# The final norm's row is loaded one unit of gathers later, and the last core gathers for all 80 rows of tile 1

## The chip, the cores and the metric

The kernel runs on all 8 cores of one Trainium2 chip. The cores don't talk to each other: each works on its own tokens, and rows that several cores need are computed by each of them. The metric is the device time in microseconds (us) of the slowest core; lower is better. A profiled execution also gives every core's span, from its first to its last instruction.

## What is computed

One step of a two-layer decoder trunk on 256 prompt tokens and 8 x 4 sample tokens, model width 1024, all in fp32:

```python
x = x + mixer_a(rmsnorm(x), ...)                 # gated MLP with a spatial mix
x = x + peer(rmsnorm(x), ..., u_0, v_0)          # layer 0
kv = rmsnorm(x) @ w_kv                           # one shared K/V
x = x + mixer_b(rmsnorm(x), kv, ...)             # dilated windows, 12 heads
x = x + peer(rmsnorm(x), ..., u_1, v_1)          # layer 1
return rmsnorm(x, final_norm), ...
```

`peer` is the costly part. Each token has 8 heads; each head scores 2 x 128 half keys, takes the best 16 of the 16 x 16 best pairs, and gets 16 of 16384 experts:

```python
expert = e1 * 128 + e2
a = einsum('td,thkd->thk', h, u_tab[expert])
coef = softmax(top_s) * gelu(a)
y = einsum('thk,thkd->td', coef, v_tab[expert])
```

A row of u and its row of v lie side by side in HBM, 8192 bytes together. A token takes 8 x 16 = 128 such rows.

## The kernel before

**Tiles and units.** Each core holds 208 token rows for layer 0: tile 0 of 128 rows, and tile 1 of 80 rows (B0). Their peer work is cut into *units* (UNITS). Units 0 to 7 are tile 0, one head each, partitions being tokens. Units 8 to 12 are tile 1: 16 tokens x 8 heads on the 128 partitions. U1 = 13 is the first unit of layer 1: units 13 to 16 hold 64 rows x 2 heads each, for the tokens that this core owns. A unit has 16 gathers (TOP), so there are 272 in all; a gather brings one expert row of 8192 bytes to each of 128 partitions.

**One gather's way.** GpSimd (pool) issues the indirect DMA (line 474) into one of 8 ring slots. VectorE takes the dot product of the u half with the normed row (line 1428), ScalarE makes gelu, times the gate, and a scaled diagonal (lines 1079, 1081, 1087), and TensorE adds the v half by a product with that diagonal (line 678) and counts `values_done`. Gather n waits for `values_done` to reach n - 7, as it writes over the slot of gather n - 8.

**Routing.** VectorE turns a unit's scores into expert numbers in four parts laid between the dots. For units 0 and U1 nothing runs beside it, and the first eight numbers are given out early: they raise `half_ready`, the other eight `idx_ready` (line 1407). In layer 1 VectorE makes hq, the normed and gained row of which all dots of layer 1 are taken, right after them (line 1598, raising `hq_ready`); it reads the gain of layer 1 from the tile `grow`.

**The tile `grow`.** It holds one gain row on all partitions, 512 KB as loaded, and is filled three times by GpSimd's queue: for layer 0, for layer 1 (line 439) and for the final norm (line 449). The third load may start only once hq is made, and its row is read at the very end (line 1613, after a wait for `gain_swapped` at 32).

**Between the layers.** At u == U1, ahead of that unit's gathers, GpSimd loads layer 1's gain, clears a tile, saves keys and values (lines 442 to 446), waits for `hq_ready` (448) and loads the final row (449). Engines run their instructions in order, so the gathers of unit 13 stand behind all of that. The attention's tiles share the memory of the ring's slots; they are read before unit 13's scores can be made.

**Rows that are not needed.** `core_constants` works out for each core which rows of tile 1 anybody needs (`needed`): its own rows, and those whose keys and values its own queries read. For other rows the table `skip` adds OFF = 128 to the half key numbers, so the expert number is out of bounds and the gather moves no data for that partition; `spx`, with which TensorE spreads the tile's normed rows over the heads, has zeros for them. The host reads keys and values of each token from some core that has them. Cores 4 to 6 are built like the last one (core 7): 77 of 80 rows needed, 15 own rows in layer 1; core 0 has 76 and 50, core 3 has 32 and 58, core 1 none and 64.

Of the kernel before, what the change touches and what calls it, by code (L numbers as in the profile page):

```python
# [29 lines left out]
NCORES = 8  # L30
# [66 lines left out]
def slot(n):  # L97

    return 15 if n % S == S - 1 and n < LAST_SLOT else (n + 1) % S
# [12 lines left out]
U1 = PH + NBLOCK  # L112
# [66 lines left out]
def build(nc, i, o):  # L179
    with ExitStack() as ctx:  # L180
# [28 lines left out]
        def places(r):  # L209
            return ring[:, r, :] if r < MIXER else late[:, r - MIXER, :]  # L210
# [130 lines left out]
        def used(n):  # L341

            name = [x for x, _ in STREAM if FIRST_BLOCK[x] <= n][-1]
            b = n - FIRST_BLOCK[name]
            return {"w_in_v": (v_full, b + 1) if b % 2 else (v_half, b // 2 + 1),
                    "w_in_u": (u_full, 2 * b + 2), "w_out": (out_full, b + 1), "peer_q0": (q_full, QUERY_ORDER.index(2 * b + 1) + 1),
                    "w_k": (k_full, AC + 2 * b + 2), "w_q": (bq_full, 2 * b + 2), "w_v": (val_full, 2 + b + 1),
                    "w_o": (x2_full, b + 1), "peer_q1": (q1_full, b // 2 + 1) if b % 2 else (q1_half, b // 2 + 1)}[name]
# [8 lines left out]
        def landing(n):  # L357

            return landed[PLACE_OF[n]], 16 * PLACE_OF[:n + 1].count(PLACE_OF[n])
# [48 lines left out]
        @block.gpsimd  # L408
        def _(pool):
            pool.memset(ones[:], 1.0).then_inc(ones_set, 1)  # L410
            pool.dma_start(ident[:], i["ident"]).then_inc(ident_loaded, 16)

            pool.wait_ge(*landing(1))
            for t, s in ((wsX, "wsX"), (ws1, "ws1"), (maskX, "maskX"), (mask1, "mask1")):
                pool.dma_start(t[:], i[s]).then_inc(mix_loaded, 16)
            pool.dma_start(vgain[:], i["vgain"].partition_broadcast(P)).then_inc(mix_loaded, 16)
            pool.wait_ge(*landing(5))
            pool.dma_start(bs[:], i["bs"].partition_broadcast(P)).then_inc(mix_loaded, 16)
            pool.dma_start(grow[:], i["grow"][0].partition_broadcast(P)).then_inc(rows_loaded, 16)
            for t, s in ((skT, "skT"), (iota, "iota"), (twin, "twin"), (slopes, "slopes"), (spx, "spx"), (sel64, "sel64"), (skip, "skip"),  # L420
                         (own_row, "own_row")):
                pool.dma_start(t[:], i[s]).then_inc(consts_loaded, 16)

            pool.wait_ge(v_full, 8)
            for m, p0, r0, rn in PIECES:
                pool.dma_start(xr[p0:p0 + rn, m, :], i["x_rows"][r0:r0 + rn]).then_inc(rows_loaded, 16)

            pool.wait_ge(v_ready, 2)
            pool.dma_start(o["av_x"], v[:, 0, :]).then_inc(av_saved, 16)
            pool.dma_start(o["av_w"], v[0:NW, 1, :]).then_inc(av_saved, 16)  # L430
            limit = pool.to_reg(NEXP - 1)
            for u in range(NU):
                layer = UNITS[u][0]
                if u == U1:

                    pool.wait_ge(values_done, U1 * TOP)

                    pool.wait_ge(h_ready, 2)
                    pool.dma_start(grow[:], i["grow"][1].partition_broadcast(P)).then_inc(gain_swapped, 16)
                    pool.memset(Qd[:], 0.0).then_inc(queries_cleared, 1)  # L440
                    pool.wait_ge(k_moved, AC + 1)
                    pool.dma_start(o["kT"][:, :, 0:T0 - SHIFT], kT[:, :, SHIFT:T0]).then_inc(kv_saved, 16)
                    pool.dma_start(o["kT"][:, :, T0 - SHIFT:T0], kT[:, :, 0:SHIFT]).then_inc(kv_saved, 16)
                    pool.wait_ge(val_moved, 4)
                    for m, p0, r0, rn in PIECES:
                        pool.dma_start(o["v"][r0:r0 + rn], vrow[p0:p0 + rn, m, :]).then_inc(kv_saved, 16)

                    pool.wait_ge(hq_ready, 1)
                    pool.dma_start(grow[:], i["grow"][2].partition_broadcast(P)).then_inc(gain_swapped, 16)
                if u == U1 - 2:  # L450

                    pool.wait_ge(scores_full, U1)
                    pool.wait_ge(dots_done, (PH + 2) * TOP)
                    pool.memset(aq[:], 0.0).then_inc(queries_cleared, 1)
                for k in range(TOP):
                    n = u * TOP + k

                    if k == 0 and u in (0, U1):
                        pool.wait_ge(half_ready, 1 + (u == U1))
                    elif k in (0, 8):  # L460
                        pool.wait_ge(idx_ready, u + 1)
                    if n < S - 1:

                        pool.wait_ge(*used(FIRST_BLOCK["w_out"] + n + 1))
                    if n == S - 1:

                        pool.wait_ge(out_full, FC // 2)
                    if n == LAST_SLOT:

                        pool.wait_ge(*used(PLACE_OF.index(0, FIRST_BLOCK["peer_q0"])))  # L470
                    if n >= S:

                        pool.wait_ge(values_done, n - S + 1)
                    pool.indirect_dma_start(places(slot(n)), None, i[f"uv{layer}"],  # L474
                                            bass.IndirectOffsetOnAxis(expert[:, u, k:k + 1], 0),
                                            bounds_check=limit, oob_is_err=False).then_inc(
                                                row_landed[n % S], 16)
# [1176 lines left out]
def positions():  # L1654

    return (np.arange(T0) - SHIFT) % T0


def block_position(n, t):

    turn = 2 * (t % 8) + t // 8
    group = n >= FIRST_GROUP
    return GROUPS[group][0] + GROUPS[group][1] * turn + n - group * FIRST_GROUP


def slot_of(t):

    return t % TB * SLOTS + t // TB


def core_constants(core):

    tok = np.array(core_tokens(core))
    sample = tok < 0
    seq = np.where(sample, 1 + (-1 - tok) // NS, 0)
    at = np.where(sample, (-1 - tok) % NS, tok)
    chunk = np.where(sample, 0, tok // CHUNK)
    same = (seq[:, None] == seq[None, :])
    reads = same & (chunk[:, None] == chunk[None, :]) & (at[:, None] <= at[None, :])
    out = {"maskX": reads[:P, :P], "mask1": reads[P:, P:T0]}  # L1680
    row = np.arange(TV)
    again = (core < LATE) & (row >= P) & ~sample & (chunk == 0)
    late_own = (row >= P - (NPROMPT - SPLIT) // 4) & (row < P)
    own = (row >= Q0) & (row < Q0 + T1) if core < LATE else late_own
    if core < LATE:
        own &= (row >= P - len(EARLY[core][0])) & (row < P + NW + len(EARLY[core][1]))
    q, k = Q0 + np.arange(NQ), positions()
    dist = np.zeros((NQ, NG, T0))
    needed = own[k].copy()
    for g, (w, d) in enumerate(zip(WINDOWS, DILS)):  # L1690
        gap = at[q][:, None] - at[k][None, :]
        ok = same[q][:, k] & (gap >= 0) & (gap % d == 0) & (gap <= w) & ~again[k][None, :]
        needed |= ok[own[q]].any(0)
        dist[slot_of(np.arange(NQ)), g] = np.where(ok, -gap, -1e30)
    out["dist"] = np.concatenate([dist, dist])
    t = np.arange(TB)
    spx, skip = np.zeros((B0, NBLOCK, PH, TB)), np.zeros((P, NU))
    for n in range(NBLOCK):
        p = block_position(n, t)
        spx[p, n, :, t] = needed[p][:, None]  # L1700
        skip[:, PH + n] = np.tile(np.where(needed[p], 0, OFF), PH)
    mine = np.zeros(T1)
    mine[slot_of(np.arange(T1))] = own[q]
    skip[:, U1:] = np.tile(np.where(mine > 0, 0, OFF), 2)[:, None]
    out["spx"], out["skip"], out["own_row"] = spx.reshape(B0, NBLOCK, P), skip, np.tile(mine, 2)[:, None]
    return {n: np.ascontiguousarray(a, dtype=np.float32) for n, a in out.items()}
# [126 lines left out]
```

## Time and profile before

| | us |
|---|---|
| median of 3 runs | 1074.46 |
| lowest, highest | 1071.83, 1074.58 |
| the profiled execution | 1071.25 |
| its span, core 0 (the slowest) | 1069.7 |
| its spans, all cores | 1045.1 to 1069.7 |

In rows of the trace PE is TensorE, PEld its weight loads, DVE VectorE, ACT ScalarE, POOL GpSimd and SP the engine that issues the other DMAs. Times are us from the span's start unless marked ns; L474 is line 474 of the kernel. Brackets at a row's end give the idle time ahead of it and what ended that. PEclk is TensorE's granted clock as a share of full speed. A DMA share is the mean busy share of a core's 16 DMA engines.

### The profile page before, as it was taken

The page shows a single profiled execution, that of the slowest core. Times are in us where ns is not written, and L with a number is a line of the kernel's source. Part 1 is how long each engine was busy: PE and PEld are TensorE (multiplying, and loading weights), DVE is VectorE, ACT ScalarE, POOL GpSimd, SP SyncE. Part 2 cuts the span into 40 slices and gives each one's busy share as a digit, 9 for nine tenths or more (in the row PEclk, how much of TensorE's full clock was granted, in tenths as well). Part 3 has the DMA queues.
Part 4 walks back from the last instruction along what each step waited for, and adds up shares of the span by engine and source line. Part 5 has one row for each costly group of instructions (what it writes and reads, how often), then busy time and mean ns, then how long its engine had stood idle before and what let it go on. Part 6 is the DMA issues. An engine that isn't in the chain of part 4 may idle for free.

```text
span 1069.7 us, 12819 instructions; the slowest of 8 cores (1045.1 to 1069.7 us)
## 1 busy us (share of the span) xinstructions
PE 775.1 (72%) x3446; PEld 369.3 (35%) x3446; DVE 567.7 (53%) x1388; ACT 386.0 (36%) x1097; POOL 330.0 (31%) x307
## 2 busy tenths in 40 slices
PE   6999998477667676756565566898659984765664
PEld 6899652144323232310111011553316641211110
DVE  3632246446455555555555587766532445766454
ACT  3541013433243434342434435445422312444333
POOL 1200004433332433332333335445510004344440
PEclk8999999687766776665656578898967996677667
DMA  8999828999999999999999999999996758999992
GB/s 267 326 313 305 269 89 260 331 330 334 330 331 333 334 339 331 337 335 334 331 334 339 396 378 386 357 396 421 399 339 249 262 186 254 311 332 324 319 343 112
DMA packets 50663, 336.82 MB, mean 315 GB/s; under 512 B 8488, under 2 KB 8536, under 8 KB 10904
## 3 DMA queue, kind: packets, MB, share of 16 engines
q0 software_dynamic: 41344, 274.82, 73.5%
q1 hardware_dynamic: 9248, 61.17, 17.2%
q8 instruction: 29, 0.48, 0.2%
q14 instruction: 42, 0.34, 0.1%
HBM read 352.19 MB, written 2.65 MB: 332 GB/s over the span
## 4 chain that ended last, share of the span: by engine, by line
DMA 47%; PE 28%; DVE 9%; issue 8%; ACT 6%; POOL 1%; DVEq 0%; ACTq 0%; POOLq 0%; SPq 0%
DMA ring<-in_uv,expert 45%; PE ps L678 7%; PE ps L559 5%; DVE ring L1428 4%; PE ps L546 3%; DMA late<-in_uv,expert 2%; ACT diag L1087 1%; PE ps L517 1%; PE ps L776 1%; PE ps L581 1%; PE ps L518 1%; PE ps L519 1%; DMA ring<-in_w_in_v 1%; PE ps L735 1%; ACT coef L1081 1%
## 5 line engine op out<-in xcount | busy, mean ns | idle before, releaser
L678 PE MATMUL ps<-ring,diag 64*64 64x512 f32 (+1 forms) x1472 | 375.9, 843 | 255.3 <-ACT diag L1087 253.0
L474 POOL DMA_INDIRECT ring<-in_uv,expert x256 | 295.5, 1154 | 533.4 <-PE ps L678 401.9
L1428 DVE SCALAR_TENSOR_TENSOR ring<-ring,hrow 128x1024 f32<-128x1024 f32 x128 | 156.6, 1225 | 183.7 <-DMA ring<-in_uv,expert 180.1
L678 PEld LDWEIGHTS ps<-ring,diag 64*64 64x64 f32 (+1 forms) x1472 | 75.6, 168 | 511.0 <-issue 508.9
L1079 ACT ACTIVATE coef<-coef,stat 128x1 f32<-128x1 f32 x128 | 37.6, 294 | 225.2 <-DVE ring L1428 205.1
L1428 DVE SCALAR_TENSOR_TENSOR ring<-ring,hq 128x1024 f32<-128x1024 f32 x64 | 78.0, 1225 | 60.0 <-DMA ring<-in_uv,expert 58.7
L1428 DVE SCALAR_TENSOR_TENSOR ring<-ring,qT 128x1024 f32<-128x1024 f32 x64 | 77.9, 1226 | 55.2 <-DMA ring<-in_uv,expert 48.5
L1079 ACT ACTIVATE coef<-coef 128x1 f32<-128x1 f32 x144 | 29.1, 202 | 179.2 <-DVE ring L1428 177.8
L1081 ACT ACTIVATE coef<-coef,gate 128x1 f32<-128x1 f32 x272 | 80.1, 294 | 26.3 <-ACT coef L1079 1.1
L1087 ACT ACTIVATE diag<-ident,coef 128x128 f32<-128x128 f32 x128 | 51.4, 401 | 18.7 <-ACT coef L1081 0.4
L559 PE MATMUL ps<-ring,uT 128*128 128x512 f32 (+1 forms) x128 | 56.7, 594 | 0.0
L581 PEld LDWEIGHTS ps<-hT,late 128*128 128x128 f32 x224 | 47.6, 248 | 17.9 <-issue 17.4
L581 PE MATMUL ps<-hT,late 128*128 128x208 f32 (+2 forms) x224 | 51.4, 399 | 0.0
L546 PE MATMUL ps<-xT,ring 128*128 128x208 f32 x256 | 47.3, 341 | 0.2 <-ACT uT L1023 0.2
L546 PEld LDWEIGHTS ps<-xT,ring 128*128 128x128 f32 x256 | 44.5, 190 | 0.7 <-issue 0.5
L678 PE MATMUL ps<-late,diag 64*64 64x512 f32 x128 | 29.3, 1000 | 14.1 <-ACT diag L1087 14.0
L1087 ACT ACTIVATE diag<-sel,coef 128x64 f32<-128x64 f32 x80 | 27.8, 348 | 11.8
L517 PE MATMUL ps<-w_hi,xg_hi 128*128 128x512 f32 x64 | 26.2, 409 | 7.3 <-DVE w_lo L1242 7.3
L1079 ACT ACT_TABLE_LOAD x18 | 23.1, 1283 | 22.1 <-DVE ring L1428 21.8
L559 PEld LDWEIGHTS ps<-ring,uT 128*128 128x128 f32 (+1 forms) x128 | 21.2, 170 | 28.6 <-issue 28.6
L1428 DVE SCALAR_TENSOR_TENSOR late<-late,hrow 128x1024 f32<-128x1024 f32 x16 | 19.6, 1225 | 19.9 <-DMA late<-in_uv,expert 19.9
L1242 DVE TENSOR_TENSOR w_lo<-ring,w_hi 128x1024 fp32r<-128x1024 f32 x16 | 19.1, 1223 | 13.7 <-ACT w_hi L978 13.7
(259 smaller groups left out, 877.8 us busy)
## 6 DMA issues: line engine op xcount, KB each, us to landing
late<-in_peer_q SPq DMA_DIRECT2D x13, 1024.0 KB, 11.1
ring<-in_w_in_v SPq DMA_DIRECT2D x8, 1024.0 KB, 22.6
ring<-in_w_in_u SPq DMA_DIRECT2D x8, 1024.0 KB, 31.5
ring<-in_w_out SPq DMA_DIRECT2D x8, 1024.0 KB, 19.9
ring<-in_uv,expert POOLq DMA_INDIRECT x256
ring<-in_peer_q SPq DMA_DIRECT2D x3, 1024.0 KB, 7.0
late<-in_w_k SPq DMA_DIRECT2D x3, 1024.0 KB, 12.1
late<-in_w_v SPq DMA_DIRECT2D x3, 1024.0 KB, 11.5
```

The lines of the kernel that those rows point to most:

```text
L474: pool.indirect_dma_start(places(slot(n)), None, i[f"uv{layer}"], bass.IndirectOffsetOnAxis(expert[:, u, k:k + 1], 0), bounds_check=limit, ...
L517: pe.matmul(out, xg_hi[:, c, rows], w_hi[:, n % 2, cols], start=(c == 0), stop=False)
L518: pe.matmul(out, xg_hi[:, c, rows], w_lo[:, PLACE_OF[n], cols], start=False, stop=False)
L546: last = pe.matmul(ps[:, 4 + f % 2, 0:T0], places(r)[:, at:at + P], hvT[:, c, 0:T0], start=(c == 0), stop=(c == DC - 1))
L559: last = pe.matmul(ps[0:tn, 2 * m + n, :], uT[:, f, t0:t0 + tn], places(r)[:, at:at + 512], start=(f == 0), stop=(f == FC - 1))
L581: last = pe.matmul(ps[:, 4 + j % 2, cols], places(r)[:, at:at + P], hT[:, c, cols], start=(c == 0), stop=(c == DC - 1))
L678: last = pe.matmul(ps[half * HALF:(half + 1) * HALF, to, :], diag[rows, n % DIAGS, cols], places(slot(n))[rows, at:at + 512], start=first, ...
L1079: act.activation(coef[:, n:n + 1], coef[:, n:n + 1], ACT.Gelu_apprx_tanh, scale=norm_scale(u)).then_inc(gelu_done, 1)
L1081: act.activation(coef[:, n:n + 1], coef[:, n:n + 1], ACT.Copy, scale=gate[:, u, n % TOP:n % TOP + 1]).then_inc(coef_ready, 1)
L1087: act.activation(diag[:, n % DIAGS, 0:wide], eye, ACT.Copy, scale=coef[:, n:n + 1]).then_inc(diag_ready, 1)
L1242: dve.tensor_tensor(w_lo[:, PLACE_OF[n], cols], places(PLACE_OF[n])[:, cols], w_hi[:, n % 2, cols], ALU.subtract).then_inc(w_low, 1)
L1428: dve.scalar_tensor_tensor(out=rows, in0=rows, scalar=1.0, in1=h, op0=ALU.mult, op1=ALU.mult, accum_out=coef[:, n:n + 1]).then_inc(dots_do ...
```

## The change

The wait for `hq_ready` and the load of the final row leave the block at u == U1 and get a condition of their own, so that they come ahead of the gathers of unit 14: on GpSimd's queue they are moved past the 16 gathers of unit 13, and past nothing else. And the last core's table `needed` is set to True throughout, which changes its `skip` and `spx`.

```diff
@@ gpsimd, for u in range(NU): if u == U1: @@
                     pool.wait_ge(val_moved, 4)
                     for m, p0, r0, rn in PIECES:
                         pool.dma_start(o["v"][r0:r0 + rn], vrow[p0:p0 + rn, m, :]).then_inc(kv_saved, 16)
+                if u == U1 + 1:
 
                     pool.wait_ge(hq_ready, 1)
                     pool.dma_start(grow[:], i["grow"][2].partition_broadcast(P)).then_inc(gain_swapped, 16)
@@ core_constants(core) @@
         needed |= ok[own[q]].any(0)
         dist[slot_of(np.arange(NQ)), g] = np.where(ok, -gap, -1e30)
     out["dist"] = np.concatenate([dist, dist])
+    if core == NCORES - 1:
+        needed[:] = True
     t = np.arange(TB)
```

## Rows read from the trace of the kernel before

**Rows 1.** The cores of the profiled execution: span and mean granted clock.

```profile
core 0: 1069.7 us, clock 0.769
...
core 3: 1068.9 us, clock 0.760
core 4: 1064.9 us, clock 0.773
...
core 6: 1059.2 us, clock 0.774
core 7: 1061.0 us, clock 0.773
```

**Rows 2.** The page, core 0: chain that ended last, shares of the span.

```profile
DMA 47%; PE 28%; DVE 9%; issue 8%; ACT 6%; POOL 1%; DVEq 0%; ACTq 0%; POOLq 0%; SPq 0%
```

**Rows 3.** Stretches of core 0: busy us (x count) by engine, PEclk, DMA share, GB/s.

```profile
880.00:886.00 6.00, 4.50 (x38) 2.73 (x36) 4.85 (x16) 2.58 (x5) 0.02 (x1) 1.00 0.01 3
...
900.00:1050.00 150.00, 99.17 (x280) 23.25 (x280) 95.09 (x218) 58.95 (x190) 63.17 (x56) 0.68 0.96 327
```

**Rows 4.** Timeline of core 0, 879 to 895: start us, us, engine, line [idle before <-releaser].

```profile
879.78 0.17 DVE L1407 SCALAR_TENSOR_TENSOR expert<-keys 128x8 uint32<-128x8 f32 x1
...
884.11 1.28 DVE L1598 SCALAR_TENSOR_TENSOR hq<-ps,stat,grow 128x1024 f32<-128x1024 f32 x1
...
885.98 0.57 POOL L449 DMA_DIRECT2D grow<-in_grow  x1 [35.32 <-DVE hq L1598]
886.86 1.07 POOL L474 DMA_INDIRECT ring<-in_uv,expert  x1 [0.30 <-issue]
...
894.43 1.23 DVE L1428 SCALAR_TENSOR_TENSOR ring<-ring,hq 128x1024 f32<-128x1024 f32 x1 [8.63 <-DMA ring<-in_uv,expert]
```

**Rows 5.** Timeline of core 0 at the first gather of layer 0.

```profile
158.78 0.17 DVE L1407 SCALAR_TENSOR_TENSOR expert<-keys 128x8 uint32<-128x8 f32 x1
...
159.88 1.08 POOL L474 DMA_INDIRECT ring<-in_uv,expert  x1 [83.06 <-DVE expert L1407]
```

**Rows 6.** Timeline of core 7, 916 to 929, VectorE alone.

```profile
916.64 0.17 DVE L1407 SCALAR_TENSOR_TENSOR expert<-keys 128x8 uint32<-128x8 f32 x1
...
922.43 0.23 DVE L1436 TENSOR_SCALAR gate<-gate,gsum 128x16 f32<-128x16 f32 x1
928.01 1.23 DVE L1428 SCALAR_TENSOR_TENSOR ring<-ring,hq 128x1024 f32<-128x1024 f32 x1 [5.35 <-DMA ring<-in_uv,expert]
```

**Rows 7.** Timeline of core 7, GpSimd alone: start of layer 1, its gathers 1 and 17.

```profile
923.68 1.07 POOL L474 DMA_INDIRECT ring<-in_uv,expert  x1 [0.27 <-issue]
...
958.17 1.29 POOL L474 DMA_INDIRECT ring<-in_uv,expert  x1 [5.96 <-PE ps L678]
```

**Rows 8.** Stretches of core 7: tile 1 of layer 0, then layer 1.

```profile
600.00:750.00 150.00, 106.28 (x391) 43.97 (x391) 92.11 (x225) 57.57 (x176) 55.75 (x51) 0.74 0.97 328
950.00:1050.00 100.00, 72.14 (x264) 19.59 (x262) 82.62 (x186) 55.49 (x181) 63.95 (x49) 0.88 0.47 121
```

**Rows 9.** Timeline of core 7: first dot of units 9 to 12.

```profile
654.47 1.23 DVE L1428 SCALAR_TENSOR_TENSOR ring<-ring,qT 128x1024 f32<-128x1024 f32 x1 [1.84 <-ACT qT L1066]
...
701.74 1.23 DVE L1428 SCALAR_TENSOR_TENSOR ring<-ring,qT 128x1024 f32<-128x1024 f32 x1 [1.84 <-ACT qT L1066]
...
748.63 1.25 DVE L1428 SCALAR_TENSOR_TENSOR ring<-ring,hrow 128x1024 f32<-128x1024 f32 x1 [2.18 <-DMA ring<-in_uv,expert]
...
799.63 1.23 DVE L1428 SCALAR_TENSOR_TENSOR ring<-ring,qT 128x1024 f32<-128x1024 f32 x1 [1.98 <-ACT qT L1066]
```

**Rows 10.** A stretch of core 0, and one of core 1 within it.

```profile
590.00:790.00 200.00, 147.17 (x596) 62.38 (x596) 134.55 (x312) 87.03 (x275) 91.80 (x78) 0.81 0.97 385
...
620.00:770.00 150.00, 127.55 (x629) 62.79 (x630) 119.49 (x273) 81.25 (x261) 88.33 (x67) 0.94 0.08 17
```

**Rows 11.** Queue of the gathers, core 0, then core 7: packets, MB, share.

```profile
q0 software_dynamic: 41344, 274.82, 73.5%
...
q0 software_dynamic: 41344, 239.19, 68.4%
```

## The prediction

> **What bounds the kernel now.** I read the list of cores first [rows 1], because the time is that of the slowest of eight and the two edits touch different cores. Core 0 ends last at 1069.7 us, core 3 0.8 us ahead of it, core 4 at 1064.9, and core 7, the one core whose tables change, at 1061.0: 8.7 us of room. Then the chain that ended last [rows 2]: 47% of core 0's span is DMA, nearly all of it the gathers of expert rows. The stretches show why: from 900 to 1050 us, which is layer 1, core 0's DMA engines are 96% busy at 327 GB/s [rows 3]; core 7 is as full (97%, 328 GB/s) in tile 1 of layer 0, but only 47% in layer 1, where VectorE is busy 82.6 of 100 us [rows 8]. So late cores are bound by gathered bytes to the end, core 7 by bytes in tile 1 and by its engines in layer 1. Last I read the timeline where layer 1 starts [rows 4, 6, 7].
>
> **Edit 1, the load of the final row, on every core.** Before layer 1 GpSimd waits for `hq_ready`, issues the load of `grow`, then the gathers. On core 0 the first eight expert numbers are written at 879.78 (0.17 us), hq is made from 884.11 for 1.28, the load goes out at 885.98, the first gather at 886.86, and its dot product starts at 894.43 after 8.63 us of idle VectorE [rows 4]. Without the wait the first gather hangs on `half_ready` alone. Layer 0 has that very hand-over: numbers at 158.78, gather at 159.88, 1.10 us later [rows 5]. So the gather goes to 879.78 + 1.10 = 880.88, and starts 886.86 - 880.88 = 6.0 us earlier. Nothing else is in its way: DMA is 1% busy from 880 to 886 [rows 3], and the attention tiles that lie in the ring's slots were read for the scores from which the numbers come.
>
> What is late next? On core 0 the bytes. The load's 0.52 MB takes 1.6 us at 327 GB/s [rows 3]; it no longer stands ahead of the first gather, but it now stands among the others, so it is moved and not saved. Counted from the first issue of any DMA the work starts 885.98 - 880.88 = 5.1 us earlier; counted from the gather, 6.0. I take 5.5 for DMA-bound cores, bounds 5.1 and 6.0. On core 7 the first dot needs hq and the gates: these end at 922.43 + 0.23 = 922.66, the gather would leave at 916.64 + 1.10 = 917.74 and, with the 928.01 - 923.68 = 4.33 us that it takes today behind the load, land by 922.1 [rows 6, 7]. So hq becomes what is waited for: first dot at about 922.8 instead of 928.01, 5.2 us earlier. Bounds 4.3 (the moved gathers run beside the routing on VectorE and each may take 1 us more) and 5.9 (the shift of the gather itself).
>
> What does the load cost in its new place? It is issued after gather 16, 0.57 us and some 0.3 us to the next instruction [rows 4]. On core 7 GpSimd stands idle 5.96 us there, waiting for TensorE to free a slot (gather 17, at 958.17) [rows 7], so 0.9 us is covered; without that cover the cost would be 0.9. The wait for `hq_ready` ahead of it has long been met, because the dots of unit 13 need hq. Queued behind it are the gathers of unit 14 alone. The row itself is wanted only at the end, some 100 us later. SP's queue isn't touched.
>
> **Edit 2, the last core.** From the tables that `core_constants` builds, 77 of core 7's 80 rows of tile 1 are needed; of the three that aren't, one each falls in units 8, 9 and 10. A row that isn't needed gets 128 added to its key, so its expert number is out of bounds and its gather moves nothing. The queue totals bear this out: core 0 has 32512 rows to move and core 7 28160; 4352 rows of 8192 bytes are 35.65 MB, and the queues differ by 274.82 - 239.19 = 35.63 MB at equal packet counts [rows 11]. The edit adds 3 tokens x 8 heads x 16 experts = 384 rows = 3.15 MB, at 328 GB/s [rows 8] 9.6 us, on a core whose DMA is 97% busy there. Nothing hides that: no engine is slower than the bytes. The same trace has a second reading. Units 9 and 10 (120 rows to a gather) take 701.74 - 654.47 = 47.3 and 46.9 us, unit 11 (128 rows) 51.0 [rows 9], so eight more rows cost up to 3.9 us a unit, 11.8 for three; unit 11 has other routing too, so this is the upper bound. The lower one is 3.15 MB at the 385 GB/s that core 0 reaches [rows 10], 8.2. I take 9.6, since it goes by the bytes. On the other engines these rows cost nothing: dots, weights and products run over all 128 partitions whatever is skipped.
>
> Why core 0 is faster there bears on this. While core 1 gathers nothing (8% DMA, 17 GB/s) core 0 moves 385 GB/s; otherwise cores run at about 330 [rows 3, 8, 10]. The Trainium skill, page "HBM Reference", section "Specifications (TRN2)", says that two cores of a domain share its bandwidth and that one streaming alone gets well above its share; the trace agrees. By that rule core 7's tail would run at the higher rate once core 6 is done with tile 1, the extra would be 8.2 us and core 7 would end at 1064.0; with 9.6 it ends at 1065.4. Core 6 goes on from there to load keys and weights, so I stay with 9.6.
>
> **The sum, in the profiled execution.** Core 0: 1069.7 - 5.5 = 1064.2. Core 3: 1068.9 - 5.5 = 1063.4. Core 4: 1064.9 - 5.2 = 1059.7. Core 7: 1061.0 + 9.6 - 5.2 = 1065.4. The last core is now core 7, and the span falls by 1069.7 - 1065.4 = 4.3 us. The profiled execution took 1071.25 (span plus 1.55), the median of the three runs is 1074.46, 3.2 above. Taken from that median: 1074.46 - 4.3 = **1070.2 us**. With edit 2's bounds core 7 ends between 1064.0 and 1067.6; with edit 1's between 1064.7 and 1066.3. Both together, no lower than core 0's own: 1063.7 to 1068.5, that is 1068.5 to 1073.3 in the runs. About 0.3%, 3.2 us, is what a measurement can tell from no change: faster begins below 1071.2, slower above 1077.7.
>
> **Rivals.**
> - *Core 0 or 3 stays last.* The three runs stand up to 3.3 us above the profiled one; if that excess is the DMA-bound cores' alone, or core 7's extra rows come at the pair's higher rate, then edit 2 is hidden behind core 0 and all of edit 1 shows: 1074.46 - 5.5 = 1069.0. For it: 1.2 us separate the two in my sum. Against: the rate needs an idle partner. Chance 0.24.
> - *Core 7 starts from where core 4 is.* Both gather the same number of rows, yet core 4 ended at 1064.9 [rows 1]. From there core 7 ends at 1064.9 + 9.6 - 5.2 = 1069.3, 0.4 below core 0 of before: 1074.1, no change. Chance 0.14.
> - *Edit 1 does not do what it says.* The gathers leave early but the end doesn't move, because the slots come free only at TensorE's pace and its first products wait for hq and for a query block that precedes them. Then core 0 stays at 1069.7 and core 7 ends at 1070.6: 1075.4. For it: GpSimd does wait for TensorE to free a slot [rows 7]. Against: the DMA share of 96%; a full queue that starts earlier ends earlier. Chance 0.08.
> - *Slower: core 7's extra bytes on a core without room.* The mechanism is the 9.6 us of edit 2 minus the 5.2 us of edit 1, a net +4.4 on one core. It decides the end from the point where core 7 of before stands within 4.4 us of the last; were it level with core 0, the time would be 1074.46 + 4.4 = 1078.9. For it: nothing in the code makes core 7 early, and cores 4 and 6, with the same rows to move, lie 5.7 us apart. Against: 8.7 us of room in the trace, and core 6 lies still lower, at 1059.2 [rows 1]. Chance 0.09.
> - *The forecast*, core 7 last at 1070.2, own range 1068.5 to 1073.3: chance 0.45, of which about a fifth lies above 1071.2.
>
> **How the numbers follow.** Faster by over 0.3%: the first rival whole and four fifths of the forecast, 0.24 + 0.36 = 0.60, and 0.02 of the others. Within 0.3%: 0.09 + 0.14 + 0.07 = 0.30. Slower: 0.08, the rest of the two last rivals. The range goes from 1066.5 (core 0 last, and runs at the level of the fastest of before, 1071.83 - 5.5 = 1066.3) to 1074.5, which takes in core 4's case and leaves out the two dearest.
>
> **What the profile of the changed kernel would show.** Edit 1: core 0's first gather of layer 1 about 1.1 us after the eighth expert number, VectorE's wait ahead of the first dot about 2 us instead of 8.63, on core 7 almost none; the load of `grow` between gathers 16 and 17, in an idle stretch. Edit 2: core 7's gather queue at 242.3 MB, units 9 and 10 about 50.5 us each, its hq some 10 us later, and core 7 last or within 2 us of core 0. Wrong would be the forecast if units 9 and 10 don't grow, if core 0's last dot moves by much less than 5 us, or if core 7 lay nearer the last core than here.

## The result, and the profile after

| | before | changed |
|---|---|---|
| median | 1073.81 us (8 runs, 1071.83 to 1106.32) | 1069.53 us (8 runs, 1067.12 to 1071.35) |
| ratio | | 0.9957, 95% interval 0.9943 to 0.9972 |
| profiled execution | 1071.25 | 1067.30 |
| its last core | core 0, 1069.7 | core 0, 1065.8 |

The two highest runs of before (1106.32 and 1097.48) were disturbed (the cores of one die take longer at a lower granted clock), and neither they nor runs like them are in a ratio or a mean here. By the ratio the change saves 4.6 us (0.43%; the interval goes from 3.0 to 6.1), by the medians of the table 4.3. The forecast was 1070.2, so its size held; which core ends last did not come out as forecast. The list of cores of the changed kernel (span, mean granted clock) answers to [rows 1]:

```profile
core 0: 1065.8 us, clock 0.764
core 1: 1040.3 us, clock 0.781
core 2: 1051.9 us, clock 0.784
core 3: 1061.3 us, clock 0.768
core 4: 1061.1 us, clock 0.778
core 5: 1055.5 us, clock 0.775
core 6: 1060.5 us, clock 0.759
core 7: 1063.1 us, clock 0.752
```

Core 0 is still last and came down by 3.9 us; core 7, which I had last, went up by 2.1 and stays 2.7 us short of it. Over all 8 runs the mean spans are 1067.0 us on core 0, 1065.9 on core 3 and 1062.9 on core 7; core 0 was last five times, core 3 twice, core 5 once, core 7 never.

**Edit 1** is in the timeline of core 0 (start us, us, engine, line, idle before and its releaser), against [rows 4]:

```profile
881.10 0.17 DVE L1408 SCALAR_TENSOR_TENSOR expert<-keys 128x8 uint32<-128x8 f32 x1
...
882.13 1.08 POOL L475 DMA_INDIRECT ring<-in_uv,expert  x1 [30.14 <-DVE expert L1408]
...
885.43 1.28 DVE L1599 SCALAR_TENSOR_TENSOR hq<-ps,stat,grow 128x1024 f32<-128x1024 f32 x1
...
888.79 1.23 DVE L1429 SCALAR_TENSOR_TENSOR ring<-ring,hq 128x1024 f32<-128x1024 f32 x1 [1.67 <-DMA ring<-in_uv,expert]
```

The first gather now leaves 1.03 us after the eighth expert number (1.10 forecast) and 3.30 us ahead of hq. From the start of hq to the first dot it is 3.4 us where it was 10.3, and VectorE waits 1.67 us instead of 8.63. From the start of hq to the core's end it is 1065.8 - 885.4 = 180.4 us, before 1069.7 - 884.1 = 185.6: 5.2 us less, 5.5 forecast. The same on core 7, with the row's load in its new place, against [rows 6, 7]:

```profile
923.84 0.17 DVE L1408 SCALAR_TENSOR_TENSOR expert<-keys 128x8 uint32<-128x8 f32 x1
...
924.87 1.08 POOL L475 DMA_INDIRECT ring<-in_uv,expert  x1 [30.15 <-DVE expert L1408]
...
928.17 1.28 DVE L1599 SCALAR_TENSOR_TENSOR hq<-ps,stat,grow 128x1024 f32<-128x1024 f32 x1
...
929.78 1.22 DVE L1429 SCALAR_TENSOR_TENSOR ring<-ring,hq 128x1024 f32<-128x1024 f32 x1
...
952.97 0.99 POOL L475 DMA_INDIRECT ring<-in_uv,expert  x1 [3.22 <-PE ps L679]
953.96 0.59 POOL L450 DMA_DIRECT2D grow<-in_grow  x1
960.78 1.60 POOL L475 DMA_INDIRECT ring<-in_uv,expert  x1 [6.23 <-PE ps L679]
```

Here no wait stands ahead of the first dot: it begins 1.6 us after hq, as soon as the gates are made. From hq to the end 140.0 us became 134.9, that is 5.1, forecast 5.2. The load goes out between gathers 16 and 17; gather 17 then still waits 6.23 us for TensorE, so its issue is covered.

**Edit 2** is in the queue of core 7's gathers (packets, MB, share), which has the 3.15 MB more that were worked out from [rows 11]:

```profile
q0 software_dynamic: 41344, 242.34, 69.7%
```

and in the first dots of its units 9 to 12, against [rows 9]:

```profile
655.02 1.23 DVE L1429 SCALAR_TENSOR_TENSOR ring<-ring,qT 128x1024 f32<-128x1024 f32 x1 [2.14 <-DMA ring<-in_uv,expert]
...
705.84 1.23 DVE L1429 SCALAR_TENSOR_TENSOR ring<-ring,qT 128x1024 f32<-128x1024 f32 x1 [1.84 <-ACT qT L1067]
...
756.94 1.23 DVE L1429 SCALAR_TENSOR_TENSOR ring<-ring,hrow 128x1024 f32<-128x1024 f32 x1 [1.84 <-ACT hrow L1067]
...
807.04 1.23 DVE L1429 SCALAR_TENSOR_TENSOR ring<-ring,qT 128x1024 f32<-128x1024 f32 x1 [1.97 <-ACT qT L1067]
```

Units 9 and 10 take 50.8 and 51.1 us, where they took 47.3 and 46.9; unit 8 grew by 0.8 alone. The start of hq moved from 921.0 to 928.2, and core 6, whose program is unchanged in tile 1, moved its own from 919.0 to 926.2. Much of that is scatter between executions: in six kernels of the experiments that leave the tables of cores 6 and 7 alone, hq starts at 923.9 to 933.4 on core 6 and at 926.0 to 929.9 on core 7, and their units 9 and 10 on core 7 take 46.9 to 50.3 us.

The rates scatter less. The stretch from 620 to 800 us, most of tile 1, in the kernel before, core 6 and then core 7 (busy us and count by engine, PEclk, DMA share, GB/s in the last column):

```profile
620.00:800.00 180.00, 132.43 (x489) 57.07 (x485) 109.75 (x256) 69.04 (x217) 68.77 (x59) 0.75 0.98 332
...
620.00:800.00 180.00, 129.05 (x484) 55.26 (x484) 109.81 (x259) 69.09 (x216) 69.91 (x60) 0.77 0.97 330
```

in the changed kernel, in the same order:

```profile
620.00:800.00 180.00, 131.05 (x472) 56.51 (x472) 108.65 (x256) 68.66 (x213) 65.37 (x58) 0.72 0.97 324
...
620.00:800.00 180.00, 131.82 (x457) 55.45 (x456) 106.34 (x252) 65.71 (x206) 65.95 (x57) 0.72 0.99 332
```

in the second part of the change alone, where core 7 has all 80 rows too:

```profile
620.00:800.00 180.00, 131.19 (x476) 56.18 (x474) 109.86 (x257) 69.84 (x216) 64.68 (x58) 0.74 0.97 325
...
620.00:800.00 180.00, 128.56 (x467) 56.30 (x464) 107.33 (x253) 68.22 (x210) 62.02 (x58) 0.77 0.99 334
```

and in the first part alone, where it has 77 as before:

```profile
620.00:800.00 180.00, 125.47 (x480) 52.51 (x476) 109.80 (x256) 69.14 (x215) 72.51 (x60) 0.80 0.98 328
...
620.00:800.00 180.00, 134.30 (x464) 56.80 (x464) 108.76 (x254) 69.73 (x214) 66.90 (x58) 0.71 0.97 325
```

With 80 rows core 7 moves 332 and 334 GB/s. With 77 it moves 323 to 330 in seven kernels: the kernel before, and the six below that leave both tables alone, as far as "All rows of tile 1 on core 0". Core 6 reads 324 and 325 beside a core 7 with 80 rows, and 324 to 332 in those seven. The pair together moves 656 and 659 GB/s with the added rows and 650 to 662 without them. So core 7's rate rose with its rows and the pair's did not. Whether core 6 itself lost rate is within the scatter of the executions.

### The profile page after: what moved, and what is told of

It reads as the page before. It is cut to its first block, busy times and chain, and to the rows that moved or that the text cites. A ratio compares the mean times of both kernels' runs of the same rounds, so it can differ in the third digit from the quotient of the medians.

```text
span 1065.8 us, 12819 instructions; the slowest of 8 cores (1040.3 to 1065.8 us)
## 1 busy us (share of the span) xinstructions
PE 784.5 (74%) x3446; PEld 373.4 (35%) x3446; DVE 567.0 (53%) x1388; ACT 385.8 (36%) x1097; POOL 341.0 (32%) x307
## 4 chain that ended last, share of the span: by engine, by line
DMA 47%; PE 28%; issue 9%; DVE 8%; ACT 5%; POOL 1%; ACTq 0%; DVEq 0%; another core or an unknown queue 0%; POOLq 0%; SPq 0%
DMA ring<-in_uv,expert 40%; PE ps L679 7%; DMA late<-in_uv,expert 6%; PE ps L560 5%; DVE ring L1429 4%; PE ps L547 3%; PE ps L736 2%; PE ps L582 1%; POOL ring L475 1%; ACT diag L1088 1%; PE ps L518 1%; PE ps L777 1%; PE ps L520 1%; PE ps L519 1%; ACT coef L1082 1%
## 5 line engine op out<-in xcount | busy, mean ns | idle before, releaser
L679 PE MATMUL ps<-ring,diag 64*64 64x512 f32 (+1 forms) x1472 | 383.8, 858 | 239.4 <-ACT diag L1088 228.0
L475 POOL DMA_INDIRECT ring<-in_uv,expert x256 | 306.2, 1196 | 556.5 <-PE ps L679 385.2
L1429 DVE SCALAR_TENSOR_TENSOR ring<-ring,hrow 128x1024 f32<-128x1024 f32 x128 | 156.5, 1224 | 183.1 <-DMA ring<-in_uv,expert 179.7
L582 PEld LDWEIGHTS ps<-hT,late 128*128 128x128 f32 x224 | 49.9, 258 | 18.5 <-issue 17.8
L582 PE MATMUL ps<-hT,late 128*128 128x208 f32 (+2 forms) x224 | 53.9, 413 | 0.0
L547 PE MATMUL ps<-xT,ring 128*128 128x208 f32 x256 | 47.3, 341 | 0.2 <-ACT uT L1024 0.2
L547 PEld LDWEIGHTS ps<-xT,ring 128*128 128x128 f32 x256 | 44.5, 190 | 0.7 <-issue 0.5
L679 PE MATMUL ps<-late,diag 64*64 64x512 f32 x128 | 27.0, 922 | 18.0 <-ACT diag L1088 18.0
L1080 ACT ACT_TABLE_LOAD x18 | 23.1, 1283 | 15.2 <-DVE ring L1429 12.6
## 6 DMA issues: line engine op xcount, KB each, us to landing
ring<-in_w_out SPq DMA_DIRECT2D x8, 1024.0 KB, 20.1
```

The source lines that it names most:

```text
L547: last = pe.matmul(ps[:, 4 + f % 2, 0:T0], places(r)[:, at:at + P], hvT[:, c, 0:T0], start=(c == 0), stop=(c == DC - 1))
L582: last = pe.matmul(ps[:, 4 + j % 2, cols], places(r)[:, at:at + P], hT[:, c, cols], start=(c == 0), stop=(c == DC - 1))
L679: last = pe.matmul(ps[half * HALF:(half + 1) * HALF, to, :], diag[rows, n % DIAGS, cols], places(slot(n))[rows, at:at + 512], start=first, ...
L1080: act.activation(coef[:, n:n + 1], coef[:, n:n + 1], ACT.Gelu_apprx_tanh, scale=norm_scale(u)).then_inc(gelu_done, 1)
L1429: dve.scalar_tensor_tensor(out=rows, in0=rows, scalar=1.0, in1=h, op0=ALU.mult, op1=ALU.mult, accum_out=coef[:, n:n + 1]).then_inc(dots_do ...
```

## Experiments

Spans "as means" are over a kernel's runs; the kernel before, measured beside the first four kernels in 28 runs, has 1071.9 on core 0, 1070.3 on core 3, 1067.8, 1067.7, 1067.0 and 1066.5 on cores 4 to 7 (standard errors 0.4 to 0.8). So core 7 has 5.4 us of room on average, not the 8.7 of the one profiled execution.

### The first part alone

```diff
+                if u == U1 + 1:
 
                     pool.wait_ge(hq_ready, 1)
```

> The first part of the change alone: the wait for hq_ready and the load of the final row go ahead of unit 14's gathers; the last core's table stays as before. Theory (early gathers): from the start of hq to the end every core gains 5 to 6 us (core 0 before: 1069.7 - 884.1 = 185.6), so the time falls by 5.3 us (ratio 0.995). If core 7 set the end of the changed kernel (the forecast), this kernel is 1 to 2 us faster than the changed one; if core 0 or 3 sets it (first rival), the two are equal within 0.5 us. Rival (edit 1 does nothing): ratio 1.000.

1069.52 us, ratio 0.9943 (0.9922 to 0.9965). Core 0's mean is 1066.5, core 3's 1064.7. From hq to the end, in the profiled execution, core 0 takes 179.1 us and core 7 132.8, which is 6.5 and 7.2 less than before, somewhat above the 5 to 6 expected. All of the gain is here, and the changed kernel's 0.9957 doesn't differ from it beyond the intervals: the end is set mostly by cores 0 and 3 in both. Core 7's mean is 1063.0 here and 1062.9 in the changed kernel, so between these two kernels its three added tokens can't be seen in its span (error 1.8).

### The second part alone

```diff
+    if core == NCORES - 1:
+        needed[:] = True
```

> The second part alone: all 80 rows of tile 1 needed on core 7, the load where it was. Theory private rate: core 7's span grows by 9.6 us, from 1061.0 to 1070.6, core 6's stays near 1059; the time rises by 0.5 to 1.5 us, ratio 1.001. Rival shared rate: the pair of cores 6 and 7 pays together, core 7 grows by some 5 to 7 us and core 6 by 3 to 5; no core passes core 0 and the ratio is 1.000. Spans are compared as means over the runs of both kernels.

1074.16 us, ratio 1.0000 (0.9984 to 1.0017). Core 7's mean rose by 3.7 us (1066.5 to 1070.2), core 6's by 2.6 (1067.0 to 1069.6), each with a standard error of about 1. The 9.6 us of the private rate are ruled out on core 7. Both rises lie below what the shared rate was expected to give (5 to 7 and 3 to 5). That core 6 rises at all isn't settled: between the first part alone and the changed kernel its mean went the other way, from 1063.8 to 1061.2 (error 1.5).

### Ten rows of tile 1 fewer on core 7

```diff
+    if core == NCORES - 1:
+        for n in range(NBLOCK):
+            p = block_position(n, np.arange(TB))
+            needed[p[needed[p]][-2:]] = False
```

> A larger dose the other way, to tell the two theories of the pair apart: on core 7 ten further rows of tile 1, two in each of its five units, count as not needed, so their layer-0 experts are left out (10 x 128 rows of 8192 bytes, 10.5 MB). Private rate: core 7 starts its hq 10.5 / 0.328 = 32 us earlier (889 instead of 921.0) and core 6's hq stays at 919.0. Shared rate: both gain, core 7 20 to 30 us and core 6 some 5 to 16 us. The time itself stays, as core 0 ends last: ratio 1.000.

1075.16 us, ratio 1.0005 (0.9986 to 1.0024). Means: core 7 fell by 15.2 us to 1051.3, core 6 by 6.4 to 1060.6 (standard errors 1.1 and 1.0). Cores 4 and 5 stayed (1067.1 and 1067.7). The list of cores of the profiled execution:

```profile
core 6: 1056.6 us, clock 0.783
core 7: 1047.1 us, clock 0.781
```

A core that gathers less makes its neighbour faster: core 6's 6.4 us are five times their error. Core 7 itself got half of what its own rate would give (32 us), and less than the 20 to 30 us that I expected of a shared one.

### The wait kept, the load moved

```diff
                     pool.wait_ge(hq_ready, 1)
+                if u == U1 + 1:
                     pool.dma_start(grow[:], i["grow"][2].partition_broadcast(P)).then_inc(gain_swapped, 16)
```

> The wait for hq_ready stays ahead of unit 13's gathers and only the load moves to unit 14. If the gain of edit 1 is the early start of the gathers, little is left: the first gather leaves 0.9 us earlier than before, the first dot on core 0 about 2.5 us earlier (0.9 for the issue, 1.6 for the load's bytes ahead of it), and the end moves 1 us at most (ratio 0.999). Rival, the load itself was what cost: the ratio falls to 0.995 as in the first part alone.

1076.77 us, ratio 1.0014 (0.9995 to 1.0032). No gain, if anything a small loss: core 0's mean is 1074.5, 2.6 above, while cores 4 to 7 are 0.7 to 3.1 lower. The timeline of core 0:

```profile
883.16 0.17 DVE L1408 SCALAR_TENSOR_TENSOR expert<-keys 128x8 uint32<-128x8 f32 x1
...
887.50 1.28 DVE L1599 SCALAR_TENSOR_TENSOR hq<-ps,stat,grow 128x1024 f32<-128x1024 f32 x1
...
889.71 1.08 POOL L475 DMA_INDIRECT ring<-in_uv,expert  x1 [35.66 <-DVE hq L1599]
...
895.91 1.22 DVE L1429 SCALAR_TENSOR_TENSOR ring<-ring,hq 128x1024 f32<-128x1024 f32 x1 [6.72 <-DMA ring<-in_uv,expert]
```

The first dot does come earlier, 8.4 us after hq's start instead of 10.3, yet from hq to the end it is 185.4 us, as before (185.6). So on core 0 getting the load's bytes out of the way alone brings nothing; that would fit bytes that come due later, which this kernel doesn't show. The gain of edit 1 is the gathers' start ahead of hq.

### The first part, and no load at all

```diff
-                if u == U1 + 1:
-                    pool.wait_ge(hq_ready, 1)
-                    pool.dma_start(grow[:], i["grow"][2].partition_broadcast(P)).then_inc(gain_swapped, 16)
...
-            dve.wait_ge(gain_swapped, 32)
```

> The first part of the change, and the load of the final row left out altogether, so that the last norm is gained by layer 1's row. It prices the load. Theory (moved, not saved): its 0.52 MB are still paid among the gathers of the DMA-bound cores, so core 0's and core 3's spans fall by a further 1.6 us against the first part alone and cores 4 to 7 don't move; ratio 0.9925 to 0.9935 against before. Rival (the load is free where the change puts it): the same as the first part alone, 0.9943.

1068.15 us, ratio 0.9933 (0.9913 to 0.9953), inside what was expected. Core 0's mean is 1063.9, 2.6 below the first part alone, core 3's 1062.7, 2.0 below; core 4 lies 0.3 above it and cores 5 to 7 lie 0.8, 2.5 and 2.0 below, with standard errors of 1 to 2. Core 0's 2.6 (error 1.0) fits a load that is moved and not saved, at 1.6 us or a little more; cores 6 and 7, where nothing was expected, fell nearly as far, so these runs don't settle it.

### The first part, and half the load

```diff
-                    pool.dma_start(grow[:], i["grow"][2].partition_broadcast(P)).then_inc(gain_swapped, 16)
+                    pool.dma_start(grow[0:T1, :], i["grow"][2].partition_broadcast(T1)).then_inc(gain_swapped, 16)
```

> The first part alone, and the final row is loaded to 64 partitions only, those that the last norm reads: 0.26 MB instead of 0.52. Half of what leaving out the load brings: 0.8 us on cores 0 and 3, nothing on cores 4 to 7; ratio 0.994, not told from the first part alone by these runs. It is the version that I would expect to be the fastest, by a hair, and it computes everything.

1068.82 us, ratio 0.9954 (0.9935 to 0.9973); core 0's mean 1066.4. It is no better than the first part alone, as far as these runs can tell.

### All rows of tile 1 on core 1

```diff
+    if core == 1:
+        needed[:] = True
```

> All 80 rows of tile 1 needed on core 1, which gathers none of them before; the load where it was. It tests whether the two cores of a pair draw on one rate. Shared rate: core 1 then moves some 330 GB/s in tile 1, and core 0, whose program is unchanged, falls from 385 to some 330 GB/s: its units 8 to 11 take 48 to 51 us instead of 40 to 45, its hq starts 35 to 45 us later than 884, and the time rises to 1105 to 1115. Private rate: core 0 keeps its 385 GB/s and its span; only core 1 grows, from 1045 by some 85 us (its units of 31 to 37 us become 51), to 1130 or so.

1143.3 us. Core 0, unchanged in its program, ended at 1111.0 in the profiled execution instead of 1069.7: its hq began at 923.1 instead of 884.1, and units 8 to 11 took 51.8, 49.0, 46.3 and 51.6 us instead of 44.5, 39.5, 40.5 and 40.4. A stretch of core 0 and the same of core 1:

```profile
650.00:750.00 100.00, 74.25 (x306) 36.57 (x304) 61.54 (x153) 40.79 (x125) 39.48 (x34) 0.82 0.94 318
...
650.00:750.00 100.00, 75.52 (x296) 37.55 (x296) 60.18 (x148) 39.24 (x118) 35.34 (x33) 0.78 0.99 338
```

In the kernel before core 0 moves 394 GB/s in this stretch (its line stands in the next section); here it moves 318 beside a core 1 at 338. That is the shared rate, near the expected numbers for core 0. The granted clock of the two cores is lower as well (0.753 and 0.728, before 0.769 and 0.773), so some of the 41 us may not be the rate's; cores 2 and 3 of the same die moved little, to 1064.7 and 1070.6 over the four runs (before 1061.5 and 1068.3). The total I had wrong: I gave core 1 no growth under that theory, but its own 10240 rows took it to 1139.8, and it ended last.

### All rows of tile 1 on core 0

```diff
+    if core == 0:
+        needed[:] = True
```

> The last core's edit made on core 0 instead, which has no room: 80 rows of tile 1 needed where it had 76, 4 x 128 rows, 4.2 MB more, with a partner (core 1) that gathers nothing meanwhile. Full price at core 0's own rate of 385 GB/s: 10.9 us, so core 0 ends at 1080.6 in an execution like the profiled one and the ratio is 1.009 to 1.010. If added rows cost only some 1.3 us each, as on core 7, it is 5 us, ratio 1.005. Core 1 doesn't move in either case.

1076.57 us, ratio 1.0022 (1.0005 to 1.0039): neither the 10.9 us of the full price nor the 5 of the lower one. Core 0's mean rose by 2.1 us, from 1071.6 to 1073.7, and its units 8 to 11 took 165.1 us in the trace where they had taken 164.8. A stretch of core 0 in the kernel before and, in the second fence, in this one:

```profile
650.00:750.00 100.00, 85.57 (x380) 43.88 (x376) 71.51 (x172) 47.52 (x150) 50.34 (x42) 0.86 0.97 394
```

```profile
650.00:750.00 100.00, 83.48 (x382) 41.79 (x378) 71.70 (x171) 46.95 (x148) 51.32 (x42) 0.89 1.01 416
```

The rate went from 394 to 416 GB/s and the pace stayed. So the bytes don't seem to bind core 0 in tile 1, in spite of a DMA share of 97%; where the 2.1 us arise the trace doesn't show. Two kernels on another chip tested that.

### An eighth of the bytes less on core 0, by heads and by tokens

```diff
+    if core == 0:
+        needed[:] = True
...
+    if core == 0:
+        spx[:, :, PH - 1, :] = 0
+        skip[(PH - 1) * TB:, PH:U1] = OFF
```

> On core 0 all 80 rows of tile 1 count as needed, but the eighth head of them is left out: partitions 112 to 127 gather nothing in units 8 to 12, an eighth of the bytes (10.5 MB). With all heads core 0 took 165.1 us for units 8 to 11 and its span was 1073.7 as a mean over the runs. Theory (a gather lasts as long as the DMA engine with the most rows needs, and the rows of one partition class are one engine's): sixteen neighbouring partitions take one row from every engine, so an eighth of the time goes, some 15 to 20 us of core 0's units 8 to 12, if the bytes bind there at all. Rival (the time goes by the bytes): the same as in the next run, since both leave out the same bytes. Rival (another engine than DMA binds core 0 there): nothing moves in either.

```diff
+    if core == 0:
+        needed[:] = True
+        for n in range(NBLOCK):
+            needed[block_position(n, np.arange(2))] = False
```

> On core 0 all rows of tile 1 but the first two tokens of each unit: again an eighth of the bytes left out (10.5 MB), now partitions 0 and 1 of every sixteen. Theory of the fullest DMA engine: nothing is gained, as the engines of the other classes have as many rows as before; core 0's units 8 to 11 stay at 165 us and its span at 1073.7. Rival (by bytes): 15 to 20 us, as in the run before this one.

Their times, and those of the two kernels below, aren't used: they ran on other chips, on which the kernel before took as little as 1061.2 and 1062.1 us. The stretches within an execution can be read. Core 0's units 8 to 11 took 164.3 and 164.1 us, against 165.1 with every row, and 164.9 with its usual 76 rows on the same chip, in the kernel of the next section. The same stretch as above, without the head:

```profile
650.00:750.00 100.00, 84.37 (x378) 44.05 (x380) 71.56 (x168) 47.09 (x149) 50.80 (x43) 0.86 0.91 364
```

and without the tokens:

```profile
650.00:750.00 100.00, 87.54 (x385) 45.70 (x385) 71.45 (x165) 44.54 (x146) 49.91 (x41) 0.85 0.92 364
```

Both moved 364 GB/s at the same pace. The theory of the fullest DMA engine falls for this core: spread over all classes of partitions or not, leaving bytes out brought nothing. What holds is the second rival, something other than the bytes: a unit on core 0 takes some 40 us between 7/8 and 8/8 of the rows. In the stretch above VectorE waits for gathers to land for 20.1 us with every row, 20.8 without the head and 20.9 without the tokens, and from issue to landing a gather takes 13.7, 13.4 and 12.9 us in the median, so leaving out an eighth of its bytes hardly shortens it. Why it doesn't, or which other link of the loop through eight slots sets the pace, wasn't tried.

### The same head on core 7

```diff
+    if core == NCORES - 1:
+        needed[:] = True
...
+    if core == NCORES - 1:
+        spx[:, :, PH - 1, :] = 0
+        skip[(PH - 1) * TB:, PH:U1] = OFF
```

> The same eighth head left out on core 7, from its full 80 rows: 10.5 MB less than with the second part of the change alone, where cores 6 and 7 ended at 1069.6 and 1070.2 as means. There both cores of the pair gather at 330 GB/s and I take the pair's common rate to bind. By the price that thirteen tokens less had (1.45 us a token on core 7, 0.7 on core 6, against that same kernel) it is 14.5 us less on core 7 and 7 on core 6. If leaving out tokens had spared little because of the fullest engine, this spares more: 16 us or more on each.

As chips differ, I compare the time from the first dot of unit 8 to the start of hq in the profiled executions:

| kernel | tokens' worth of rows on core 7 | core 7, us | core 6, us |
|---|---|---|---|
| all kernels with 77 rows (before, 1st part, wait kept, no load, half the load, all rows on core 1, on core 0, the two above, the one below) | 77 | 320.0, 320.9, 321.4, 321.1, 323.5, 321.3, 322.0, 316.6, 320.8, 319.9 | 319.1, 322.7, 320.6, 321.8, 327.5, 323.0, 322.9, 316.6, 318.6, 317.0 |
| changed kernel, second part alone | 80 | 327.5, 324.2 | 322.9, 321.1 |
| ten fewer | 67 | 307.3 | 313.0 |
| without a head | 70 | 304.0 | 312.9 |

Against the means of the 77s (320.8 and 321.0) three tokens more cost core 7 5.1 us, and both of its 80s lie above all ten of its 77s. Core 6's 1.0 is within the scatter of its own. Seven tokens' worth less, as a head, save 16.7 and 8.1; ten fewer, as tokens, 13.4 and 8.0. Here, where both cores gather, bytes do count. Against the 80s the head saves 21.9 and 9.1 us: on core 7 more than the 14.5 expected by the price of tokens, and more than the 16 of the fullest engine, on core 6 less than those 16. That a head saves core 7 more than tokens do is one execution each and stays open.

### No rows of layer 1 on core 1

```diff
     mine[slot_of(np.arange(T1))] = own[q]
+    if core == 1:
+        mine[:] = 0
```

> On core 1 no row counts as its own in layer 1: its 64 gathers of that layer move nothing (67 MB less), and its own outputs of layer 1 are left out. Core 0's program is unchanged. If the pair's common rate binds core 0 in layer 1 (327 GB/s by its stretches, 96% DMA share), core 0 goes up to some 385 to 400 GB/s there and takes 140 to 165 us from hq to its end instead of 185; core 3, of the other pair, then ends last and the time hardly moves (1069 to 1073 where the kernel before has 1073.5). If core 0's rate is its own, it keeps its 185 us and its 327 GB/s.

Core 0's layer 1, from hq to the end, took 164.5 us instead of 185.6 (183.1 to 183.6 in the three kernels on the other chip; this one ran on a third), at the upper edge of what was expected. Its span and core 1's, and a stretch of core 0's layer 1:

```profile
core 0: 1040.0 us, clock 0.794
core 1: 967.2 us, clock 0.819
...
900.00:1020.00 120.00, 75.94 (x258) 19.67 (x255) 83.13 (x187) 54.61 (x176) 76.29 (x52) 0.83 0.94 364
```

364 GB/s, where the kernel before has 324 in the same stretch (327 over the longer one of [rows 3]) and 385 to 400 were expected. The last core's rate in layer 1 is held down by its neighbour's gathers.

## Why the prediction was right, and where it wasn't

**Edit 1: right in mechanism and size.** The gathers leave 1.03 us after their numbers; 5.2 us on core 0 and 5.1 on core 7 from hq to the end, where 5.5 and 5.2 were forecast (6.5 and 7.2 in the first part alone). Hq took over as what the first dot of core 7 waits for. Keeping the wait and moving the load gave nothing, leaving the load out took some 2 us more off core 0, which fits "moved and not saved" without proving it. "Edit 1 does not do what it says" falls.

**Edit 2: the term was mis-sized.** The step "3.15 MB, at 328 GB/s 9.6 us ... Nothing hides that" failed. In the second part alone core 7 paid 3.7 us in the means (error 0.9), and in the profiled executions it paid 5.1, both below even the lower bound of 8.2. The step took the pair's half of a common rate for a rate of core 7's own. Core 7's rate was 323 to 330 GB/s with 77 rows and 332 and 334 with 80, while the pair's sum stayed at some 655.

That the pair shares its rate is shown by the larger doses: ten tokens fewer on core 7 gave core 6 6.4 us, and core 1's gathers cost core 0 21 us in layer 1 and some 40 in tile 1. That the missing half of these three tokens was paid by core 6 isn't shown: its rise of 2.6 us (error 1.2) in the second part alone has the fall of 2.5 (error 1.5) from the first part alone to the changed kernel against it. The rival is that bytes bind core 7 only in part, as they don't bind core 0 in tile 1; that ten tokens fewer saved it 15.2 us and not 32 speaks for it, and no run separates the two. The trace of before had a sign of the shared rate in core 0's 385 GB/s, and I used that for the rate at which a lone core may run and not for who pays. What the Trainium skill, page "HBM Reference", section "Specifications (TRN2)", states, that the two cores of a domain share its bandwidth, was borne out by the runs on cores 1 and 0: 318 GB/s on core 0 with the partner gathering, 394 without.

**Which core ends last: wrong.** "The last core is now core 7" didn't come about. What did was the first rival, core 0 or 3 stays last, at 1069.0; measured 1069.5. Its reason was another than the two given: core 7 paid about half, and the single execution showed it ending too early. The room of 8.7 us that I read from one execution was too much by 3 us; with 5.4 and the full price core 7 would have ended at 1066.5 + 9.6 - 5.1 = 1071.0 on average, 4 us above where core 0 now ends. The price was too high and the room too wide, and the two errors lie in opposite directions. The forecast's two candidates for the end lay only 1.2 us apart, so that the time came out within 0.7 us of it with the wrong core last is luck.

**The slower rival** needed core 7 within 4.4 us of the last core. Its net effect was 3.7 - 5.1, below zero, so there was no such point. Its mechanism, more bytes on a core without room, was tried on core 0: four more rows there cost 0.2%, 2.1 us, not 10.9.

**"Bound by bytes" for late cores** was half right. In layer 1 core 0 is (164.5 us when the pair's other core is silent, 185.6 when it isn't). In tile 1 it isn't, between 7/8 and all of its rows, with the same DMA share of 97%.

## What to carry to other kernels

When a gather stands on a queue behind a wait that it doesn't itself need, what is saved is its latency, once; bytes that are merely moved among the transfers of a DMA-bound stage may still be paid there, which these runs suggest (2.6 us, error 1.0) and don't prove. Price added bytes with the pair of cores in mind that shares the rate: the core's own rate isn't a constant, and the last core may be sped up by taking work from its neighbour. A high DMA share doesn't prove that bytes bind; leave some out and see whether the pace changes. And room between cores is a mean over several executions, not one profile's difference.

## What was not expected of the hardware

With its neighbour silent, core 0 took 164 to 165 us for four units whether a gather's packets moved 364, 394 or 416 GB/s, and its DMA share read 91, 97 and 101%: the share followed the bytes, the pace didn't. And of a pair whose cores both gather (638 to 662 GB/s together) the core with the fuller gathers has the higher rate: with core 7's rows at 80, 77 and 67 of 80 (ten fewer) it moved 332 to 334, 323 to 330 and 303 GB/s from 620 to 800 us, and core 1 with every row moved 338 from 650 to 750 us where core 0, with 76, moved 318.
